# The operands of the decay exponents on 10 partitions instead of 128

## What was changed

`seg_r` and `seg_l` shrink from 128 partitions to 10. The 118 rows of zeros are gone from both, and with them one load of zero rows and 22 of the 30 rows of another, the four VectorE instructions that zeroed rows 32 to 127, and their semaphore; the wait for the constants counts two loads instead of three. The matmul L1021 contracts over 10 rows instead of 128; its columns, its output and its count are as before.

```diff
--- before.py
+++ after.py
@@ -771,7 +771,7 @@
         dec_f.insert(1, w.pool[:].rearrange("p g q c -> p (g q c)").rearrange("p (h l) -> p h l", l=P))
         xs, bt, zt = some("y_xs", 2, [P, W_HALF]), some("y_b", 2, [P, GROUPS * NS]), sb("y_z", [P, W_HALF])
         bT, cT = some("y_bT", 2, [P, GROUPS, P]), some("y_cT", 4, [P, GROUPS, P])
-        seg_r, seg_l = sb("y_seg_r", [P, NDH * P], F32R), sb("y_seg_l", [P, 8, P], F32R)
+        seg_r, seg_l = sb("y_seg_r", [10, NDH * P], F32R), sb("y_seg_l", [10, 8, P], F32R)
         xw, xk, cb = sb("y_xw", [P, W_HALF]), sb("y_xskip", [P, W_HALF]), some("y_cb", 2, [P, GROUPS, P])
         y, tmp = some("y_out", 2, [P, W_HALF]), sb("y_tmp", [P, W_HALF])
         tri_r, ident_r = sb("y_masks_r", [P, 2, P], F32R), sb("y_ident", [P, P], F32R)
@@ -782,7 +782,7 @@
         k = kit
         S = k.sems("y_", ("cb", "cb_copied", "weighted", "summed", "state", "seg", "exp", "skip",
                           "merged", "decays", "inside", "off_f", "off_f_read", "forward", "off_b", "off_b_read", "summed_y",
-                          "gated", "const", "zeros", "lndt_in", "rows_in", "gate_in", "masks_in", "const_in", "seg_in", "z_in", "w_in", "w_gated", "w_hi",
+                          "gated", "const", "lndt_in", "rows_in", "gate_in", "masks_in", "const_in", "seg_in", "z_in", "w_in", "w_gated", "w_hi",
                           "w_lo"))
         bT_in, bt_in, x_in, h_in, y_out = ([k.sem(f"y_{what}{n}") for n in range(2)] for what in
                                            ("bT_loaded", "b_loaded", "xs_loaded", "hb_loaded", "stored"))
@@ -873,9 +873,8 @@
                     for m in range(2):
                         g.dma_start(seg_l[2 + 4 * m:6 + 4 * m],
                                      both[m].rearrange("o (q j) l -> j (o q) l", j=4)).then_inc(S["seg_in"], 16)
-                g.dma_start(seg_r[2:32], a["seg_r"][2:32]).then_inc(S["const_in"], 16)
+                g.dma_start(seg_r[2:10], a["seg_r"][2:10]).then_inc(S["const_in"], 16)
                 g.dma_start(seg_l[0:2], a["seg_l"][0:2]).then_inc(S["const_in"], 16)
-                g.dma_start(seg_l[10:32], a["seg_l"][10:32]).then_inc(S["const_in"], 16)
                 load_rows(0)
                 g.wait_ge(S["rows_in"], 80)
                 weighted(0)
@@ -978,12 +977,6 @@
                     v.wait_ge(S["off_b_read"], c + 1)
                     v.wait_ge(S["forward"], c + 1)
                     v.tensor_tensor(y[c % 2][:], y[c % 2][:], tmp[:], ALU.add).then_inc(S["summed_y"], 1)
-                for rows in (slice(32, 64), slice(64, P)):
-                    blank = s.ident[rows].unsqueeze(1)
-                    v.tensor_scalar(seg_l[rows], blank.to_broadcast([rows.stop - rows.start, 8, P]), 0.0, None, ALU.mult)
-                    zeros = v.tensor_scalar(seg_r[rows].rearrange("p (h l) -> p h l", l=P),
-                                            blank.to_broadcast([rows.stop - rows.start, NDH, P]), 0.0, None, ALU.mult)
-                zeros.then_inc(S["zeros"], 1)
                 v.wait_ge(S["masks_in"], 32)
                 v.tensor_copy(tri_r[:], tmp[:, 0:2 * P].rearrange("p (d l) -> p d l", l=P)).then_inc(S["const"], 1)
                 v.tensor_copy(ident_r[:], s.ident[:]).then_inc(S["const"], 1)
@@ -1045,8 +1038,7 @@
                                        start=False, stop=h % 8 == 7, skip_group_check=True)
                     return mm
                 pe.wait_ge(S["const"], 2)
-                pe.wait_ge(S["const_in"], 48)
-                pe.wait_ge(S["zeros"], 1)
+                pe.wait_ge(S["const_in"], 32)
                 for c in range(2):
                     products(c)
                     for q in range(8):
@@ -2391,9 +2383,8 @@
         "tri": np.ascontiguousarray(np.stack([upper, upper.T, np.ones((P, P), f)], 1)),
         "causal": ((upper.T - 1) * 1e30).astype(f),
         "seg_r": np.concatenate([np.zeros((2, NDH * P)), 
-                                 np.tile(-1.0 * (np.arange(NDH * P) // P % 4 == np.arange(4)[:, None]), (2, 1)),
-                                 np.zeros((22, NDH * P))]).astype(f),
-        "seg_l": np.concatenate([np.ones((10, 8, P)), np.zeros((22, 8, P))]).astype(f),
+                                 np.tile(-1.0 * (np.arange(NDH * P) // P % 4 == np.arange(4)[:, None]), (2, 1))]).astype(f),
+        "seg_l": np.ones((10, 8, P), f),
         "causal_turned": np.ascontiguousarray(((upper - 1) * 1e30).astype(f)),
         "dt_bias": i["dt_bias"][0].reshape(1, NDH), "a_log": i["a_log"][0].reshape(1, NDH),
         "d_skip": i["d_skip"][0].reshape(1, HEADS),
```

## What the kernel has to compute

```python
adt = (dt * a).reshape(bsz, nc, CHUNK, G, R)
acum = jnp.cumsum(adt, axis=2)
seg = acum[:, :, :, None] - acum[:, :, None, :]
lower = jnp.tril(jnp.ones((CHUNK, CHUNK), dtype=bool))[:, :, None, None]
decay = jnp.exp(jnp.where(lower, seg, -jnp.inf))
cb = jnp.einsum('bclgn,bcsgn->bclsg', cc, bc)
y_diag = jnp.einsum('bclsg,bclsgr,bcsgrp->bclgrp', cb, decay, xd)
chunk_states = jnp.einsum('bclgn,bclgr,bclgrp->bcgrpn', bc, decay_to_end, xd)
y_off = jnp.einsum('bclgn,bcgrpn,bclgr->bclgrp', cc, h_starts, jnp.exp(acum))
y = (y_diag + y_off).reshape(bsz, n, SSD_HEADS, SSD_HEADDIM)
```

## Baseline

| | |
|---|---|
| median of 3 runs | 3410.98 us (3405.3 to 3417.35) |
| the profiled execution, its own time | 3405.3 us |
| its span in the profile | 3403.3 us |
| TensorE matmuls busy | 3177.5 us (93%) |
| VectorE busy | 1650.4 us (48%) |
| ScalarE busy | 966.6 us (28%) |
| GpSimd busy | 373.6 us (11%) |
| mean granted TensorE clock | 0.966 |

### Profiler output for the unedited kernel

The page is one execution under the profiler, slowest core; times in us unless marked ns, Lnnn a source line. Parts: engine busy times, 40 slices in busy tenths (PEclk is TensorE's granted clock), DMA queues, the critical chain, the costliest instruction groups (busy, mean ns, idle before and its releaser), DMA issues. The chain is left out here.

```text
span 3403.3 us, 37747 instructions
## 1 busy us (share of the span) xinstructions
PE 3177.5 (93%) x14940; PEld 2520.6 (74%) x14940; DVE 1650.4 (48%) x1911; ACT 966.6 (28%) x1784; POOL 373.6 (11%) x229
## 2 busy tenths in 40 slices
PE   8999999997999969977999969999999799999898
PEld 8788888876888847766888858888877455555577
DVE  4645543475014249984444443243343555564365
ACT  4422121111210145532222231233223334433310
POOL 0000000000012136652000000000000201000012
PEclk9999999998999989998999979999999699999899
DMA  6122323432226356544333342223123412210242
GB/s 216 42 61 72 107 89 127 149 109 84 88 97 219 109 166 184 180 138 155 111 112 125 115 158 65 89 87 105 56 93 93 102 38 51 62 38 7 93 130 99
DMA packets 211149, 358.99 MB, mean 105 GB/s; under 512 B 22074, under 2 KB 143674, under 8 KB 203093
## 3 DMA queue, kind: packets, MB, share of 16 engines
q1 hardware_dynamic: 187190, 324.46, 29.6%
q10 hardware_dynamic: 16368, 26.36, 2.2%
q0 software_dynamic: 7456, 6.27, 0.9%
HBM read 235.09 MB, written 121.81 MB: 105 GB/s over the span
## 5 line engine op out<-in xcount | busy, mean ns | idle before, releaser
L668 PE MATMUL p_ps<-hmT_hi,p_w_hi 128*128 128x512 f32 x1312 | 524.1, 399 | 16.4 <-ACT p_work L372 14.1
L668 PE MATMUL p_ps<-hmT_lo,p_w_hi 128*128 128x512 f32 x1312 | 512.8, 391 | 0.0
L668 PE MATMUL p_ps<-hmT_hi,p_w_lo 128*128 128x512 f32 x1280 | 500.9, 391 | 0.0
L1795 PE MATMUL p_ps<-h2T_hi,p_w_hi 128*128 128x512 f32 x800 | 329.3, 412 | 22.1 <-DVE h2T_lo L1652 22.1
L1795 PE MATMUL p_ps<-h2T_lo,p_w_hi 128*128 128x512 f32 x800 | 315.7, 395 | 0.0
L668 PEld LDWEIGHTS p_ps<-hmT_hi,p_w_hi 128*128 128x128 f32 x1312 | 247.8, 189 | 71.4 <-issue 18.6
L1795 PE MATMUL p_ps<-h2T_hi,p_w_lo 128*128 128x512 f32 x768 | 300.4, 391 | 0.0
L668 PEld LDWEIGHTS p_ps<-hmT_lo,p_w_hi 128*128 128x128 f32 x1312 | 248.0, 189 | 49.8
L668 PEld LDWEIGHTS p_ps<-hmT_hi,p_w_lo 128*128 128x128 f32 x1280 | 241.5, 189 | 52.0
L1957 PE MATMUL t_psO<-t_prob,t_v 128*65 128x512 f32 (+3 forms) x640 | 261.1, 530 | 0.9
L2014 ACT ACTIVATE t_prob<-t_psS 128x1024 f32<-128x1024 f32 (+1 forms) x160 | 150.0, 938 | 307.4 <-PE t_psS L1945 178.4
(11 more groups left out here) (382 smaller groups left out, 5812.3 us busy)
## 6 DMA issues: line engine op xcount, KB each, us to landing
p_w_raw<-in_w_in SPq DMA_DIRECT2D x66, 512.0 KB, 6.0
p_spare<-in_wada ACTq DMA_DIRECT2D x32, 512.0 KB, 5.6
p_spare<-scratch_xs_tok SPq DMA_DIRECT2D x19, 512.0 KB, 4.4
scratch_xs_tok<-p_work SPq DMA_DIRECT2D x8, 1152.0 KB, 6.1
p_work<-in_wada SPq DMA_DIRECT2D x16, 512.0 KB, 4.7
p_work<-in_x SPq DMA_DIRECT2D x16, 512.0 KB, 3.6
scratch_dT<-p_work SPq DMA_DIRECT2D x8, 1024.0 KB, 6.0
scratch_zpT<-p_work SPq DMA_DIRECT2D x8, 1024.0 KB, 4.0
```

The lines of the kernel that those rows point to most:

```text
L668: mm = pe.matmul(PS[:, c, 0:width], wt[n][:, q, :], xx[:, q, cols], start=(q == 0 and j == 0), stop=(q == KT - 1 and j == len(terms) - 1))
L1795: mm = pe.matmul(ps[:, c, :], wt[n][:, q, :], xx[:, q, c * CH:(c + 1) * CH], start=(q == 0 and j == 0), stop=(q == KT - 1 and j == len(ter ...
```

## Expected

The prediction took loads to bound the scan's start and VectorE its pace from 1250 us, TensorE close behind. Exponents about 3 us earlier, matmuls given nothing, made 3411 - 3 = 3408 us, range 3398 to 3450.

## Measured

Change in run time: +0.98%.

The time rose from 3409.02 us to 3442.84 us (medians of 4 runs each), a ratio of 1.0098 with a 95% interval of 1.0082 to 1.0114. The profiled execution took 3451.14 us by its own time, over a span of 3449.3 us, so it lies 8 us above the median of its kernel: what it shows of the loss is somewhat more than the loss of a usual execution.

What follows compares the result with a forecast made beforehand.

Steps and rivals of the forecast that it cites:

- an earlier start of the scan: Scan's opening: without the 88 KB load, first-chunk rows go out at least 2.22 us earlier, first exponents about 3 us earlier.
- the rival case of a falling clock: Scan: 10-row matmuls hold TensorE's clock up less, giving about 3432 us; slower by over 0.3% had chance 0.40.
- The 88 KB load of zero rows releases TensorE's first product: Scan's opening: load into seg_l, issued at 1210.94 and landing 10.5 us later, released TensorE's first product at 1221.54.
- Nearly all of these 3 us reaches the end: Scan's opening: sums(0) products wait for GpSimd until 1225.51 but stand behind the exponents, so 3411 - 3 = 3408 us.
- 512 columns through 10 rows cost what they cost through 128: Difference matmuls in the scan: the same 512 columns stream through 10 rows in place of 128, given no gain.
- VectorE sets the pace in the scan and TensorE is close behind: Scan from 1250 us on: VectorE paces, 9.86 us busy and TensorE 10.00 us in a stretch of 10 us.
- the row named for it: Profile row of a 10 us scan stretch, cited for VectorE busy 9.86 us and TensorE 10.00 us.
- The strongest way to the other side: Scan: one more 1.7 us dip in each of 14 chunks, 24 us, about 3432; slower by over 0.3% had chance 0.40.

## Looking back

### Why the prediction was wrong

The change was forecast to take about 3 us off through an earlier start of the scan, with the matmuls on 10 rows costing nothing more or less. The kernel became 34 us slower. The stated range, 3398 to 3450 us, holds the measured 3442.84 us only because it was drawn wide enough for the rival case of a falling clock; the mechanism that was forecast did not set the time.

**The main cause is TensorE's granted clock.** The matmul that makes the differences of the cumulated sums streams 512 columns eight times in each chunk of the scan, and on 10 rows instead of 128 the clock falls to its lower level (1.2 instead of 2.4 GHz, 0.50 in a profile's row) again and again while TensorE is busy without a break. A chunk at full clock took 17.8 us after the change; a chunk with a mean clock of 0.67 took 25.5 us. Over the scan, from 1220 us to its end, the time at the lower level (twice the sum of the missing clock share of each microsecond) was 43 us in the profile before and 141 us after; 98 us more at half speed is about 49 us, an estimate from above, as a part of it falls where TensorE waits, and the scan was 45 us longer in the same two profiles (the profiled execution after was a long one; the medians differ by 34 us). The usual executions say the same: the missing share of the clock times the span is 155 us in the median of 18 executions after the change, and 121 us in that of 30 executions of the kernel before, 34 us more. That it is the rows, and not the gaps beside these matmuls, is shown by two kernels with the same chunk at full clock (17.8 us) and the same long pairs: with zeros added up to 64 rows the kernel took 3415.7 us and in its profile every chunk from the second to the last but one kept a clock of 1.00, with zeros up to 33 rows it took 3445.3 us with several chunks at 0.67. Over all their executions the missing share times the span was 123 us with 64 rows and 150 us with 33. The two ran on different chips, on which the kernel before took 3408.2 and 3407.3 us; a difference between the chips in how easily the clock falls is not excluded by that, only made unlikely. Rows of zeros count as rows here: the data that matter were 10 rows in all of them.

**The second cause is smaller: 7 to 11 us.** A matmul on 64 rows or fewer between matmuls on 128 rows holds up the next weight load by about 0.25 us, so that the difference matmul and the mask matmul behind it take 0.76 us from start to start instead of 0.55 us. TensorE's work in a chunk grows from 15.9 to 17.8 us, and the slack that it had behind VectorE is gone. With 64 rows, at a mean clock as before, the kernel was 7.5 us slower than before (ratio 1.0021), and in its profile most of that lies in the opening of the scan (30.2 us instead of 25.5 us from the first difference matmul to the first product with the forward state) and only 1.6 us in the fifteen stretches of a chunk each behind it; with a small extra matmul ahead of each difference matmul, it was 11 us slower when that ran on 10 rows (3417.2 us) than when it ran on 128 (3406.2 us). With 65 rows the hold-up is gone. The Trainium skill, TensorEngine Tiling (Array Packing), section Key Properties, says that changing the tiling mode drains TensorE. Section Available Configurations of the same page of the Trainium skill lists modes of 128, 64 and 32 rows. The traces agree, with 0.24 us of held weight load at 64 rows and none at 65; that the matmul on few rows takes such a mode is inferred from this step.

Point by point:

- *The 88 KB load of zero rows releases TensorE's first product, and without it the first exponents come about 3 us earlier.* Right, and small by a little: the first product came 5.9 us earlier in the stage and the first difference matmul 4.1 us earlier (12.0 us after the stage's first transfer instead of 16.1 us).
- *Nearly all of these 3 us reaches the end.* Wrong. The first product with the forward state came 42.2 us into the stage after the change and 41.6 us before it. The opening is full of difference and mask matmuls, 16 of each, and from the first of them to that product it took 30.2 us at a mean clock of 0.56, against 25.5 us at 0.83 before. By these profiles more than half of the 4.7 us between them is the held weight loads: with 64 rows it took 30.2 us at a clock of 0.61, with 65 rows, where nothing is held up, 26.8 us at 0.63. As the clock was low in the opening with 65 rows too, few rows are not shown to be what lowered it there.
- *512 columns through 10 rows cost what they cost through 128.* This is the step that failed. Their streaming does take the same time at the same clock, but each of them holds up the next weight load by 0.25 us, and with this many columns on so few rows the clock falls (43 us at its lower level in the scan before, 141 us after).
- *VectorE sets the pace in the scan and TensorE is close behind.* Right before the change, though the row named for it does not show it (9.86 us of VectorE and 10.00 us of TensorE in a stretch of 10 us): the chunks do, with 15.9 us of TensorE in 17.3 us, and 12 of TensorE's products with the state waited 11.8 us in all for VectorE. It is what made both costs count: TensorE had 1.4 to 1.8 us of slack in a chunk, the longer pairs used it up, and what the clock takes then goes straight to the end.
- *The strongest way to the other side: the clock falls more often on 10 rows, one dip of 3.4 us more in each of 14 chunks, 24 us, 3432 us.* The right mechanism, and it should have been the likeliest case. Its price was too low: the fourteen chunks lost 3.0 us each on average against the same ones with 64 rows, not 1.7 us, and a chunk with the clock at 0.67 lost 7.7 us, because the spells went on through the full-row matmuls behind the exponents too (from 1340 to 1357 us in one case), and the longer pairs were not in it.

The Trainium skill, TensorE: Matmul & The Clock Gate, section Part 1: The HAM clock gate, ties the clock to how busy TensorE has been and warns of idle gaps. By that rule a TensorE busy without a break would keep the clock. The rows of the chunks after the change show TensorE busy for 25.52 of 25.52 us at a mean clock of 0.67: here a busy engine is not enough, as with 64 rows it was as busy (17.80 of 17.80 us) at a clock of 1.00, and the rows in its matmuls made the difference. Where the two differ, the measurement stands.

What stays open: what lies between 33 and 64 rows was not run, and every kernel with few rows had the changes of form as well, so that few rows without them were never seen. Whether the clock would fall without the hold-ups is not shown; that the hold-ups alone do not lower it is shown by the 64 rows. 33 and 64 rows were not run on one chip.

### What to carry to other kernels

A matmul that uses few of TensorE's rows, set between matmuls on all of them, is not neutral even though its columns stream equally fast: before its operands are cut down, look whether TensorE has slack in that stage, and read the granted clock there chunk by chunk and not over the span. Here zero rows that delayed the stage's first difference matmul by 4.1 us made the kernel 34 us shorter. Where such padding is to be cheaper, make the first wait of the stage not depend on loading it (not tried here), rather than drop it.

### What the runs showed that was not expected

- Half the rows kept the clock as well as all of them did (a mean of 0.964 over nine executions and 0.9645 over 30 of the kernel before). In the profile with 64 rows, one of the shortest executions, no chunk from the second to the last but one had a dip, while with 128 and with 65 rows the clock dipped to 0.91 or 0.83 in chunks with waits for VectorE. The hold-ups of the weight load (0.25 us, 8 in a chunk) brought no dips in it, while the kernels with 1.4 to 1.8 us of idle time in a chunk had some.
- A quarter or a half of the array made no difference of its own: 10, 32, 33 and 64 rows all had full-clock chunks of 17.8 us, and 10, 32 and 33 rows all lost the clock (3442.8, 3436.2 and 3445.3 us). The step in time lies between 33 and 64 rows, the step in the pairs between 64 and 65.
- A spell at the lower clock did not end when full-row matmuls came: in one chunk it began amid the exponents at 1340 us and lasted to 1357 us, with TensorE busy throughout.
